# A decoder step on one core: the sample's queries, choice and picks begin earlier in the prompt's input projection

## The chip, the cores and the metric

One Trainium2 chip, one of its cores. The time is in device microseconds (us), from launch to end of one execution of the whole program. The engines are TensorE (PE, its weight loads PEld), VectorE (DVE), ScalarE (ACT), GpSimd (POOL) and SyncE (SP); the last one computes nothing here and issues DMAs. The trace gives TensorE's granted clock as a share of 2.4 GHz: 1.00 is 2.4 GHz, 0.50 is 1.2 GHz.

## The reference: what is computed

One step of a one-layer decoder, for a prompt of 1024 new tokens and, apart from it, for a "sample": 8 sequences with 8 new tokens each, 64 tokens in all. All numbers are float32, the model width is 1024.

```
h   = rmsnorm(x) * (1 + scale) + shift
mq, mk, mv, mo, mi, mf, sq, sk, sv = split(h @ w_in)      # 7 parts of 512 columns, and the gates mi, mf
x   = x + gate_a * (concat(mlstm(mq, mk, mv, mi, mf) * sigmoid(mo), stick_breaking(sq, sk, sv)) @ w_out)
hf  = rmsnorm(x) * (1 + scale_f) + shift_f
qry = hf @ w_query                                        # 8 heads, two halves of 128 each
sa, sb = qry halves @ sub_keys_a.T, sub_keys_b.T          # 128 scores each, per head
experts, gates = top 16 of (top 16 of sa + top 16 of sb)  # per token and head, 128 experts in all
y   = x + gate_f * sum_k gates_k * gelu(expert_u[k] . hf) * expert_v[k]
```

Every token thus picks 128 of the 16384 rows of two tables (`expert_u`, `expert_v`), 4 KB a row.

## The kernel before, in words

The program is a row of phases with a barrier between them: the sample's projection, its mLSTM and its attention, then `prompt_projection`, then `prompt_mix`, `routing` and `apply` for the prompt. The change touches `prompt_projection` alone. This phase does two things side by side.

**The prompt's projection.** The 1024 tokens are 8 tiles of 128, and `w_in` is taken in 7 sweeps of 512 columns, so there are 56 products, s = 0 to 55, with sweep n = s // 8 and tile k = s % 8. A product is 16 matmul instructions into one of four PSUM buffers `ps_p`; product s can start once the buffer of product s - 4 was read. Who reads it depends on the sweep:

- s = 0 to 15 (queries and keys): `head_norm`, ScalarE and VectorE together
- s = 16 to 23 (the output gate `mo`): `out_gate` on VectorE clamps PSUM into `og` (L998) and so frees the buffer (`read_dve`), ScalarE takes the exponential (L890), and `out_gate_end` on VectorE adds 1, takes the reciprocal and multiplies (L1004, L1006, L1009)
- s = 24 to 55: `keep`, a copy by ScalarE alone (L896), which frees the buffer (`read_act`)

SyncE stores each result from a ring of six `stage` buffers (L697, 256 KB each) and loads the next sweep's weights (`load_w`, L683, 2 MB) at the second product of a sweep.

**The sample's experts.** The 64 tokens stand twice on the 128 partitions; the upper half does heads 0 to 3, the lower half heads 4 to 7. For 8 heads TensorE makes a query (`query`, L825, one per product from product `Q_AT`) and, one product later, its scores (`score`, L836). ScalarE copies both to SBUF. Then VectorE chooses: `choose` is a generator of pieces, which `beside` the projection are taken one by one. There are 8 pieces that each take the best 16 of one row of 128 scores, one piece that forms the 50 candidate pairs of each head, and 4 pieces (`TOPS` = 13 in all) that take the best 16 pairs of a head. What is left of the generator (the subtract-and-reduce of L2252 and L2255 that finds the expert numbers, and the gates) is done at product `PICK_AT` together with `keep_choice`, which signals `made`.

On `made` GpSimd begins 128 indirect gathers (L751) of one row per partition, 128 x 4 KB each: 64 from `expert_u`, then 64 from `expert_v`. They go through a ring of six buffers `room`; a gather waits until the VectorE operation six before it is done (`used`). VectorE's order is written out by hand, by product:

```
if PICK_AT < s:
    due = min((s - PICK_AT) * 5, PICKS)      # PICKS = 64
    while dots < due:
        dot_pick(dots)                       # L1088, waits for its gather
        dots += 1
```

These lines stand behind `out_gate(s)`, `beside(s)` and `out_gate_end(s)` of the same s. The 64 dot products go to `dot`; at product `SUM_AT` ScalarE, after its own copy `keep(s)`, waits for all 64 (`used` >= `PICKS`) and takes the gelu (L952). SyncE waits for the same at s = `SUM_AT` + 1. Then `sum_pick` (L1099, L1101) adds up the 64 rows of `expert_v`, again five per product; a DMA folds the two halves (L753), and `y_sample` is stored (L735). The phase ends when all stores and this one have landed.

VectorE also has the prompt's mLSTM gates between the products (`G_AT` = 8 and on): among them `gates_kept(0)` at s = 12 (L1038), for which TensorE waits in `turn_gates(1)`, and `gates_cols` at s = `K_AT` + 1 (L1065). `K_AT` = `Q_AT` + `NQ` + 1, with `NQ` = 8.

Of the kernel before, what the change touches and what calls it, by code (L numbers as in the profile page):

```python
# [597 lines left out]


def prompt_projection(nc, io, sem, pool_dma_sem, mod_d, mix_d, sq_d, x1_d, ident, sel_head, shift_p, gain_p, cols, bm_rows, carry_all, **_):  # L600

    SWEEPS, NST, RING, NQ = 7, 6, 6, 8
# [1 line left out]
    HALF = PH // 2  # L606
    ASKED = [h for pair in zip(range(HALF), range(HALF, PH)) for h in pair]
    PICKS = HALF * TK
    G_AT, R_AT, Q_AT, C_AT = 8, 3, 9, 14
    K_AT = Q_AT + NQ + 1  # L610
    PICK_AT, SUM_AT = 23, 37
    with ExitStack() as ctx:
        sb = lambda n, s, d=F32: ctx.enter_context(nc.sbuf_tensor(n, s, d))
        ps = lambda n, s, d=F32: ctx.enter_context(nc.psum_tensor(n, s, d))
# [340 lines left out]
        def _(dve):  # L955
# [8 lines left out]
            def norm(k):  # L964
                b = k % 2
                dve.wait_ge(x_in[b], 16 * (k // 2 + 1))
                if k >= 2:
                    dve.wait_ge(h_turned, k - 1)
                dve.tensor_tensor_reduce(h[:, b, :], x[:, b, :], x[:, b, :], 1.0, 0.0, ALU.mult, ALU.add, ssq[:, b:b + 1]).then_inc(ssq_done, 1)
                dve.wait_ge(rstd_done, k + 1)  # L970
                dve.drain()
                dve.tensor_scalar(h[:, b, :], x[:, b, :], rstd[:, b:b + 1], None, ALU.mult).then_inc(h_done, 1)
                dve.drain()
                dve.sem_inc(x_free, 1)

            def keep_turned(k):
                dve.wait_ge(h_turned, k + 1)
                for j in range(KD // 2, KD):
                    t = dve.tensor_scalar(hT[:, k, j, :], ps_t[:, j, :], gain_p[:, j:j + 1], shift_p[:, j:j + 1], ALU.mult, ALU.add)
                t.then_inc(hT_dve, 1)  # L980

            def head_norm(s):
                b, g = s % 2, (sq_g, sk_g)[s // NT]
                dve.wait_ge(head_a, 2 * s + 1)
                dve.tensor_reduce(ssh[:, b, :], square[:, b, :].rearrange("p (h d) -> p h d", h=HS), AX.X, ALU.add).then_inc(head_v, 1)
                if s >= NST:
                    dve.wait_ge(stored[s % NST], 16 * (s // NST))
                dve.wait_ge(head_a, 2 * s + 2)
                v = stage[:, s % NST, :].rearrange("p (h d) -> p h d", h=HS)
                dve.tensor_tensor(v, ps_p[s % 4][:, :].rearrange("p (h d) -> p h d", h=HS),  # L990
                                  rsh[:, b, :].unsqueeze(2).broadcast_to([P, HS, DS]), ALU.mult).then_inc(read_dve, 1)
                dve.drain()
                dve.tensor_tensor(stage[:, s % NST, :], stage[:, s % NST, :], g[:, :], ALU.mult).then_inc(staged_dve, 1)

            def out_gate(s):
                dve.wait_ge(proj, s + 1)
                dve.drain()
                dve.tensor_scalar(og[:, :], ps_p[s % 4][:, :], -80.0, None, ALU.max).then_inc(og_v, 1)  # L998
                dve.drain()
                dve.sem_inc(read_dve, 1)  # L1000

            def out_gate_end(s):
                dve.wait_ge(og_a, s - 2 * NT + 1)
                dve.tensor_scalar(og[:, :], og[:, :], 1.0, None, ALU.add)  # L1004
                dve.drain()
                dve.reciprocal(og[:, :], og[:, :])  # L1006
                dve.wait_ge(stored[s % NST], 16 * (s // NST))
                dve.drain()
                dve.tensor_tensor(stage[:, s % NST, :], og[:, :], hm_g[:, :], ALU.mult).then_inc(staged_dve, 1)  # L1009
# [69 lines left out]
            def keep_choice():  # L1079
                dve.tensor_copy(ids[:, :], c.found_i[:, 0:PICKS])  # L1080
                dve.tensor_copy(gates[:, :], c.gates[:, 0:HALF, :].rearrange("p h k -> p (h k)"))
                dve.drain()  # L1082
                dve.sem_inc(made, 1)

            def dot_pick(m):
                dve.wait_ge(room_in[m % RING], 16 * (m // RING + 1))
                dve.drain()
                dve.tensor_tensor_reduce(junk[:, :], room[:, m % RING, :], hs[:, :], 1.0, 0.0, ALU.mult, ALU.add,  # L1088
                                         dot[:, m:m + 1]).then_inc(used, 1)

            def sum_pick(j):
                m = PICKS + j
                if j == 0:
                    dve.wait_ge(acted, 1)
                    dve.tensor_tensor(dot[:, :], dot[:, :], gates[:, :], ALU.mult)
                dve.wait_ge(room_in[m % RING], 16 * (m // RING + 1))
                dve.drain()
                if j == 0:
                    dve.tensor_scalar(acc[:, :], room[:, m % RING, :], dot[:, 0:1], None, ALU.mult).then_inc(used, 1)  # L1099
                else:  # L1100
                    dve.scalar_tensor_tensor(out=acc[:, :], in0=room[:, m % RING, :], scalar=dot[:, j:j + 1], in1=acc[:, :],  # L1101
                                             op0=ALU.mult, op1=ALU.add).then_inc(used, 1)
# [3 lines left out]
            TOPS = NQ + 1 + HALF  # L1106
            took, dots, sums = 0, 0, 0

            def beside(s):
                if s == R_AT:  # L1110
                    sample_norm()
                if s == R_AT + 1:
                    sample_scale()
                if s == G_AT:
                    gates_bias()
                if s == G_AT + 1:
                    gates_cap()
                if s == G_AT + 2:
                    gates_log()
                if s == G_AT + 4:  # L1120
                    gates_kept(0)
                if s == G_AT + 5:
                    gates_kept(1)
                if s == G_AT + 6:
                    gates_scan()
                if s == G_AT + 7:
                    gates_kinds()
                if s == K_AT + 1:
                    gates_cols()
# [5 lines left out]
            for s, (n, k) in enumerate(steps):  # L1135
                if n == 0:
                    if k + 1 < NT:
                        keep_turned(k + 1)
                    if k + 2 < NT:
                        norm(k + 2)  # L1140
                if s == R_AT - 1:
                    dve.wait_ge(sub_t, 1)
                    dve.tensor_copy(sub[:, :, :], ps_x[:, 0:2 * NK].rearrange("p (a n) -> p a n", a=2)).then_inc(sub_c, 1)
                if n < 2:
                    head_norm(s)
                elif n == 2:
                    out_gate(s)
                beside(s)
                if C_AT <= s < PICK_AT:
                    due = min((s - C_AT + 1) * 3 // 2, TOPS)  # L1150
                    while took < due:
                        next(pieces)
                        took += 1
                if s == PICK_AT:
                    for _ in pieces:
                        pass
                    keep_choice()
                if n == 2:
                    out_gate_end(s)
                if PICK_AT < s:  # L1160
                    due = min((s - PICK_AT) * 5, PICKS)
                    while dots < due:
                        dot_pick(dots)
                        dots += 1
                if SUM_AT < s:
                    due = min((s - SUM_AT) * 5, PICKS)
                    while sums < due:
                        sum_pick(sums)
                        sums += 1
# [1869 lines left out]
```

## Time and profile before

| | us |
|---|---|
| median of 3 runs | 3889.66 |
| lowest and highest of them | 3880.55, 3897.40 |
| the profiled execution, its own time | 3898.19 |
| its span in the trace | 3896.0 |
| first and last start of a matmul of the 56 products | 378.0, 843.0 |
| first instruction of the next phase | 867.1 |
| TensorE busy over the whole span | 3470.3 (89%) |
| VectorE busy over the whole span | 2760.8 (71%) |

The phase of the change is an eighth of the span. How to read what follows: times are counted from the span's start; "idle before" names what an engine waited for before the row's first instruction; xN is the number of instructions merged into a row. A busy TensorE is one that has matmuls under way.

### The profile page before, as it was taken

To read this page: it belongs to the slowest core of one execution; us is meant where nothing else is said; L and a number is where in the kernel's file an instruction comes from. 1 tells how busy PE (TensorE), PEld (TensorE's weight loads), DVE (VectorE), ACT (ScalarE), POOL (GpSimd) and SP (SyncE) were. 2 spreads that over 40 slices of the span, in tenths; PEclk is the share of its full clock that TensorE was granted. 3 is DMA by queue.
4 is the path that set the end of the run, shared out by engine and by line. 5 is a ranking of instruction groups with operands and counts; after the bars stand their busy time and mean duration, and the time that the engine had idled before them with its cause. 6 is when DMAs were issued, how large, how long until landed. Compare 5 with 4: busy or idle time off the path is not lost. (4 is left out here: it accounts for less than half of the span.)

```text
span 3896.0 us, 39844 instructions
## 1 busy us (share of the span) xinstructions
PE 3470.3 (89%) x13263; PEld 1951.3 (50%) x13263; DVE 2760.8 (71%) x5206; ACT 923.4 (24%) x1887; POOL 1541.0 (40%) x1341
## 2 busy tenths in 40 slices
PE   8677999978889878887489999999999999999995
PEld 3443554335555568887444444444444444444442
DVE  1352447764566637889748889788888888877777
ACT  0042210004556503556511111111111111111110
POOL 1210003750000001111147775666666666566664
PEclk9787999986888889998689999999999999999998
DMA  9654325983111156664299999999999999899997
GB/s 353 250 216 140 120 87 210 378 307 132 42 41 41 20 191 226 256 223 174 89 343 372 376 373 363 380 388 386 375 352 393 388 390 378 341 394 392 384 366 259
DMA packets 350972, 1060.49 MB, mean 272 GB/s; under 512 B 31616, under 2 KB 90288, under 8 KB 344880
## 3 DMA queue, kind: packets, MB, share of 16 engines
q0 software_dynamic: 175936, 664.89, 44.7%
q1 hardware_dynamic: 174832, 393.05, 27.6%
q8 instruction: 107, 1.75, 0.2%
q14 instruction: 97, 0.79, 0.1%
HBM read 992.26 MB, written 65.31 MB: 271 GB/s over the span
## 5 line engine op out<-in xcount | busy, mean ns | idle before, releaser
L2821 PE MATMUL psH<-XT,e_uT 128*128 128x512 f32 x2048 | 933.1, 597 | 11.0 <-ACT e_uT L2858 11.0
L2834 PE MATMUL psY<-e_v,e_W 128*128 128x512 f32 x2048 | 881.5, 592 | 0.0
L2769 POOL DMA_INDIRECT pick_u<-in_expert_u,ids x512 | 672.2, 1313 | 394.2 <-DVE pick_dot L2935 291.3
L2951 DVE SCALAR_TENSOR_TENSOR acc<-pick_v,pick_w,acc 128x1024 f32<-128x1024 f32 x508 | 652.6, 1285 | 164.7 <-DMA pick_v<-in_expert_v,ids 125.2
L2777 POOL DMA_INDIRECT pick_v<-in_expert_v,ids x512 | 573.0, 1119 | 235.2 <-issue 142.9
L2935 DVE CUSTOM_DVE_ANT_0 e_junk<-pick_u,x_rows 128x1024 bf16<-128x1024 f32 x512 | 624.6, 1220 | 22.3 <-DMA pick_u<-in_expert_u,ids 10.7
L2834 PEld LDWEIGHTS psY<-e_v,e_W 128*128 128x128 f32 x2048 | 389.1, 190 | 489.8 <-issue 489.8
L2821 PEld LDWEIGHTS psH<-XT,e_uT 128*128 128x128 f32 x2048 | 371.9, 192 | 383.7 <-issue 369.8
L781 PE MATMUL ps_p<-w_in_sb,hT 128*128 128x512 f32 x896 | 393.9, 599 | 9.3 <-ACT stage L896 9.3
L2858 ACT ACTIVATE e_uT<-psU 128x512 f32<-128x512 f32 x256 | 152.3, 596 | 734.8 <-PE psU L2813 734.7
L781 PEld LDWEIGHTS ps_p<-w_in_sb,hT 128*128 128x128 f32 x896 | 170.8, 192 | 218.4 <-issue 208.3
L2480 PE MATMUL psG<-hot_a,hot_b 128*128 128x128 f32 x1024 | 159.8, 322 | 95.2 <-ACT hot_a L2530 95.1
L2813 PEld LDWEIGHTS psU<-ident,e_u 128*128 128x128 f32 x1024 | 129.7, 143 | 158.1 <-issue 135.3
L2396 POOL MEMSET r_halves<- 128x1 f32 x1 | 0.1, 99 | 521.0 <-POOLq L104 521.0
L2480 PEld LDWEIGHTS psG<-hot_a,hot_b 128*128 128x128 f32 x1024 | 149.9, 233 | 103.4 <-ACT hot_a L2530 103.4
L751 POOL DMA_INDIRECT room<-in_expert_u,s_ids x64 | 81.5, 1274 | 294.4 <-DVEq L1082 268.7
L2862 ACT ACTIVATE pick_dot<-pick_dot 128x8 f32<-128x8 f32 x64 | 13.2, 206 | 778.7 <-DVE pick_dot L2935 778.6
L2813 PE MATMUL psU<-ident,e_u 128*128 128x128 f32 x1024 | 155.9, 276 | 21.5 <-DMA e_u<-in_expert_u 21.5
L2530 ACT ACTIVATE hot_a<-hot_a,kT 128x128 f32<-128x128 f32 x512 | 156.0, 389 | 65.3 <-DVE hot_a L2604 65.3
L1590 DVE TENSOR_SCALAR zb<-psZ,sb_bias_sb 128x128 f32<-128x128 f32 (+7 forms) x64 | 52.3, 818 | 153.8 <-PE psZ L1378 151.6
L2412 POOL TENSOR_TENSOR r_aways<-r_cand_e,r_posf 128x800 f32<-128x800 f32 x40 | 64.8, 1619 | 239.6 <-DVE r_posf L2240 239.3
L2900 DVE TENSOR_TENSOR e_W<-e_W,e_g 128x512 f32<-128x512 f32 x128 | 88.0, 688 | 68.3 <-ACT e_W L2879 68.0
(579 smaller groups left out, 4145.4 us busy)
## 6 DMA issues: line engine op xcount, KB each, us to landing
w_query_sb<-in_w_query SPq DMA_DIRECT2D x32, 2048.0 KB, 8.2
e_u<-in_expert_u SPq DMA_DIRECT2D x128, 512.0 KB, 7.2
e_v<-in_expert_v SPq DMA_DIRECT2D x128, 512.0 KB, 9.6
G_d<-G_stage SPq DMA_DIRECT2D x16, 2048.0 KB, 11.2
e_g<-G_d SPq DMA_DIRECT2D x16, 2048.0 KB
w_ada<-in_w_ada POOLq DMA_DIRECT2D x16, 1024.0 KB, 12.8
h_w_in<-in_w_in SPq DMA_DIRECT2D x7, 2048.0 KB, 15.6
w_in_sb<-in_w_in SPq DMA_DIRECT2D x7, 2048.0 KB, 16.5
```

What stands on the lines that cost most here:

```text
L781: m = pe.matmul(ps_p[s % 4][:, :], hT[:, k, j, :], w[:, n % 2, j, :], start=j == 0, stop=j == KD - 1)
L2480: m = pe.matmul(psG[:, i % 2, t, :], ob[:, i % NO, t, :], oa[:, i % NO, t, :], start=True, stop=True)
L2530: m = act.activation(oa[:, i % NO, t, :], oa[:, i % NO, t, :], ACT.Copy, scale=kT[:, d % 2, 2, n * GT + t:n * GT + t + 1])
L2769: pool.indirect_dma_start(gu[:, i % NGU, :], None, io["expert_u"][0], bass.IndirectOffsetOnAxis(ids[:, q % 2, j:j + 1], 0)).then_inc(pu_in ...
L2777: pool.indirect_dma_start(gv[:, i % NGV, :], None, io["expert_v"][0], bass.IndirectOffsetOnAxis(ids[:, q % 2, j:j + 1], 0)).then_inc(pv_in ...
L2813: t = pe.transpose(psU[:, half, j * P:(j + 1) * P], u[:, a % NU, c * P:(c + 1) * P], ident[:, :])
L2821: m = pe.matmul(psH[a % 2][:, :], uT[:, a % 2, j, :], XT[:, j, :], start=j == 0, stop=j == KD - 1)
L2834: m = pe.matmul(psY[i % NY][:, :], W[:, (b * NBK + t) % NW, k * P:(k + 1) * P], v[:, t, half_cols(half)], start=t == 0, stop=t == NBK - 1)
L2858: act.activation(uT[:, a % 2, 4 * half:4 * half + 4, :], psU[:, half, :].rearrange("p (j e) -> p j e", e=P), ACT.Copy).then_inc(u_kept, 1)
L2900: dve.tensor_tensor(w, w, g[:, :, a % NBK, :], ALU.mult).then_inc(weighed, 1)
L2935: dve.tensor_tensor_reduce(junk[:, :], gu[:, i % NGU, :], xg[:, :], 1.0, 0.0, ALU.mult, ALU.add, dot[:, i // PB % 2, i % PB:i % PB + 1]).t ...
L2951: dve.scalar_tensor_tensor(out=sums_q, in0=gv[:, i % NGV, :], scalar=wgt[:, m % 2, o:o + 1], in1=sums_q, op0=ALU.mult, op1=ALU.add).then_i ...
```

## The change

Three kinds of constants move, all in `prompt_projection`. `Q_AT` goes from 9 to 8, so the queries come after products 8 to 15 and the scores after products 9 to 16; `K_AT` follows from 18 to 17, and the loads of `w_query` follow too. `C_AT`, where the choice begins, goes from 14 to 11. `PICK_AT` goes from 23 to 19 and `SUM_AT` from 37 to 33. The count of choice pieces due at product s changes from three per two products to one per product up to s = 16, then all that is left of the first nine and two more for each further product.

```diff
-    G_AT, R_AT, Q_AT, C_AT = 8, 3, 9, 14
+    G_AT, R_AT, Q_AT, C_AT = 8, 3, 8, 11
     K_AT = Q_AT + NQ + 1
-    PICK_AT, SUM_AT = 23, 37
+    PICK_AT, SUM_AT = 19, 33
...
                 if C_AT <= s < PICK_AT:
-                    due = min((s - C_AT + 1) * 3 // 2, TOPS)
+                    due = s - C_AT + 1 if s <= Q_AT + NQ else min(NQ + 1 + 2 * (s - Q_AT - NQ), TOPS)
                     while took < due:
                         next(pieces)
                         took += 1
```

No instruction is added or removed; the engines' orders change.

## Rows read from the trace of the kernel before

**Rows 1.** Busy time by stretch: instructions in brackets, then clock, DMA share, GB/s

```profile
500.00:520.00 20.00, 15.31 (x55) 10.72 (x54) 3.26 (x5) 1.67 (x5) 0.00 (x0) 0.66 0.14 38
578.00:631.00 53.00, 53.00 (x125) 23.58 (x125) 47.77 (x111) 5.23 (x9) 0.00 (x0) 1.00 0.08 30
631.00:745.00 114.00, 105.20 (x246) 46.26 (x244) 83.46 (x132) 8.78 (x15) 86.56 (x69) 0.98 0.98 376
640.00:720.00 80.00, 80.00 (x188) 35.44 (x187) 55.50 (x90) 7.85 (x12) 59.55 (x47) 1.00 1.01 399
740.00:760.00 20.00, 14.54 (x29) 6.41 (x30) 12.79 (x17) 2.80 (x6) 12.77 (x12) 0.75 1.00 352
```

**Rows 2.** TensorE in order of time: start, length, instruction, idle before

```profile
477.69 0.65 PE L836 MATMUL ps_g<-s_sub_T,s_qT 128*64 128x128 f32 x4
478.27 3.79 PE L825 MATMUL ps_x<-hsT,room 128*128 128x64 f32 x32
481.89 7.08 PE L781 MATMUL ps_p<-w_in_sb,hT 128*128 128x512 f32 x16
...
505.76 1.87 PE L791 MATMUL ps_t<-ident,gt 128*4 128x128 f32 x8 [4.69 <-DVE gate_rows L1038]
...
578.00 158.20 PE L781 MATMUL ps_p<-w_in_sb,hT 128*128 128x512 f32 x368
745.46 98.57 PE L781 MATMUL ps_p<-w_in_sb,hT 128*128 128x512 f32 x224 [9.25 <-ACT stage L896]
```

**Rows 3.** ScalarE and SyncE in order of time

```profile
636.12 0.43 SPq L683 DMA_DIRECT2D w_in_sb<-in_w_in  x1
744.67 0.26 ACT L952 ACTIVATE s_dot<-s_dot 128x64 f32<-128x64 f32 x1 [33.99 <-DVE s_dot L1088]
```

**Rows 4.** VectorE in order of time, products 18 to 23

```profile
578.77 0.29 DVE L2198 MAX8 s_va<-s_scores 128x8 f32<-128x128 f32 x1
...
580.64 0.43 DVE L1004 TENSOR_SCALAR og<-og 128x512 f32<-128x512 f32 x1
...
586.18 1.23 DVE L1065 COPY cols<-ps_t 128x1024 f32<-128x1024 f32 x1
...
587.41 0.28 DVE L2198 MAX8 s_va<-s_scores 128x8 f32<-128x128 f32 x1
...
592.10 0.43 DVE L1004 TENSOR_SCALAR og<-og 128x512 f32<-128x512 f32 x1
...
596.81 0.69 DVE L998 TENSOR_SCALAR og<-ps_p 128x512 f32<-128x512 f32 x1
597.63 0.21 DVE L2198 MAX8 s_ts<-s_cand 128x8 f32<-128x50 f32 x1
...
599.09 0.43 DVE L1004 TENSOR_SCALAR og<-og 128x512 f32<-128x512 f32 x1
...
620.22 0.18 DVE L2250 TENSOR_SCALAR s_posf<-s_pos 128x16 f32<-128x16 uint32 x1
...
631.11 0.43 DVE L1004 TENSOR_SCALAR og<-og 128x512 f32<-128x512 f32 x1
```

**Rows 5.** The gathers on GpSimd, and VectorE's dot products

```profile
631.28 1.06 POOL L751 DMA_INDIRECT room<-in_expert_u,s_ids  x1 [268.74 <-DVEq L1082]
...
675.84 1.23 DVE L1088 CUSTOM_DVE_ANT_0 s_pick_junk<-room,hs 128x1024 bf16<-128x1024 f32 x1 [0.64 <-DMA room<-in_expert_u,s_ids]
...
742.03 1.23 DVE L1088 CUSTOM_DVE_ANT_0 s_pick_junk<-room,hs 128x1024 bf16<-128x1024 f32 x1 [0.32 <-DMA room<-in_expert_u,s_ids]
...
743.40 1.23 DVE L1088 CUSTOM_DVE_ANT_0 s_pick_junk<-room,hs 128x1024 bf16<-128x1024 f32 x1
```

**Rows 6.** The phase's end, and the next phase's first instruction

```profile
851.17 2.66 DVE L1101 SCALAR_TENSOR_TENSOR xs<-room,s_dot,xs 128x1024 f32<-128x1024 f32 x2 [1.44 <-DMA room<-in_expert_v,s_ids]
...
857.70 1.22 DVE L1175 TENSOR_TENSOR xs<-xs,x 64x1024 f32<-64x1024 f32 x1 [3.86 <-DMA xs<-xs]
...
860.23 0.51 SPq L735 DMA_DIRECT2D out_y_sample<-x  x1
...
867.10 0.90 SPq L1239 DMA_DIRECT2D lz<-out_k_prompt  x2
```

## The prediction

> **What bounds the kernel now.** I read the page first: TensorE is busy for 89% of the span, and the chain that ended last lies in the later phases. A barrier stands at the phase's end, so what counts is how far the next phase's first instruction moves from 867.10 [rows 6]; everything behind it should move by the same amount. Then I cut the phase into stretches and read each engine in order of time.
>
> From 578.00 to 736.2 TensorE runs 368 instructions, 23 products (s = 19 to 41), without a gap: 158.20 / 23 = 6.88 us a product [rows 2]. Product s therefore starts at 578.00 + 6.88 (s - 19). At product 42 it stands still for 9.25 us, for ScalarE's copy [rows 2]. ScalarE had copied product 37 and then waited 33.99 us for the 64 dot products, until 744.67 [rows 3]; the buffers of products 38 to 41 filled, and product 42 found none. The dot products come at the pace of the gathers, which began at 631.28 [rows 5]. In 640 to 720 the DMA engines are busy all the time and move 399 GB/s; before 631 their share was 0.08 [rows 1]. TensorE ends its products at 745.46 + 98.57 = 844.0 [rows 2], but the last sum ends at 853.8, the fold's result is there at 857.7, the sample's store is issued at 860.23, and the next phase starts 6.87 us later [rows 6]. So now the gathers set the phase's end, and TensorE has about 15 us to spare: 860.2 against 844.0 and about 1 us for its last copy and store.
>
> **The change, part by part.**
>
> *Queries, scores, kinds.* A score is 0.58 us and a query 3.62 (differences of starts, [rows 2]). All 8 of each still lie before product 19, as does the turn of the kinds. They are the same instructions in another order, so product 19 still starts at 578.0. The stall of 4.69 us before 505.76 [rows 2] is TensorE waiting for the copy of the gates at s = 12, which VectorE does behind product 12; neither moves. A query's 1 MB load is issued one product earlier with DMA far from full, and costs nothing. If it came late, each us would be one of TensorE.
>
> *Choice.* VectorE's prices: one piece of 128 scores 580.64 - 578.77 = 1.87; the end of a gate step and the next clamp 586.18 - 580.64 = 5.54, of which the clamp is 0.82 (597.63 - 596.81) and the end 4.71; the kinds' copy 1.23; the pair piece 592.10 - 587.41 - 1.87 = 2.82; a piece of 50 pairs 1.46; the rest at `PICK_AT` with `keep_choice` 631.11 - 620.22 = 10.89 [rows 4]. After the change: product 17 ends at 569.0 (product 18 starts behind it and the turn of the kinds, about 2 us, at 571). Clamp 17 to 569.9; at s = 17 five pieces, 2 x 1.87 + 2.82 + 2 x 1.46 = 9.5, to 579.4; gate end and clamp 18 to 584.9; kinds' copy and two pieces 4.3, to 589.2; gate end and clamp 19 to 594.8; the rest, to 605.7. The first gather is issued at about 605.8, not at 631.28: 25.5 us earlier, a little less than four products (27.5).
>
> *Dot products among the gate steps: the new cost.* Before, dots began at s = 24, behind the last gate step. Now five dots lie behind each of s = 20 to 23, in VectorE's order ahead of the next clamp, for which TensorE waits four products later. A dot costs 743.40 - 742.03 = 1.37 when its row is there [rows 5], five 6.8; with a gate step 12.4 us a product against TensorE's 6.88. The ring of six has filled by then, so the rows are there. Gate end 19 reaches 610.4; clamp 20 is done at 611.3, product 24 would start at 612.4: just in time. Then gate end and five dots, clamp 21 done at 623.6, clamp 22 at 636.0, clamp 23 at 648.3. Product 25 (grid 619.3) stalls 4.3 us; product 26 starts at 636.0, product 27 at 648.3. Product 28 needs only a copy by ScalarE and follows.
>
> The clock: after the 4.69 us stall it was 0.66 on average over 500 to 520, after the 9.25 us one 0.75 over 740 to 760 [rows 1], so it fell to 1.2 GHz in both. The second cost 98.57 - 14 x 6.88 = 2.3 us [rows 2]. Bounds for the three resumed products: nothing, or all of each at 1.2 GHz, 13.75 us. I take 2.3 each; the first two hide in the wait for the next clamp. Product 28 then starts at 648.3 + 6.9 + 2.3 = 657.5 (655.2 to 664.9) against 639.9 before, and product 38 at 726.3 (724.0 to 733.7) against 708.7.
>
> *The end of the dots.* Twenty dots are done at 659.8. From 653.5 on, when SyncE gets past the store of product 23 and issues the weights that before went at 636.12 [rows 3], the DMA is full. Left at that point: 43 gathers of 0.524 MB, two weight loads of 2.1 MB, 11 stores of 0.26 MB, 29.6 MB. At the 399 GB/s of 640 to 720 that is 74 us, at the 376 of the whole stretch 79 [rows 1]: the last dot at 729.5 or 734, with 1.5 us from landing to its end. I take 729.5, as the ramp at the start of that stretch is in the 376. The lower bound is VectorE's own pace, 659.8 + 44 x 1.37 = 720. The Trainium skill ("DMA: Bandwidth & Descriptors", Specifications) limits a core's HBM traffic to about 358 GB/s. By that the same bytes take 83 us and the last dot is at 738, which by the steps below would make the kernel 5 us slower rather than faster; the stretch at 399 GB/s speaks against it.
>
> *The stall moves with `SUM_AT`.* ScalarE now copies product 33 and waits, so it is product 38 that finds no buffer. Before, gelu at 744.67 let product 42 start at 745.46, 0.8 later [rows 2, 3]. So product 38 starts at the later of 726.3 and 729.5 + 0.8 = 730.3. It and the 17 behind it take 123.8, and the clock 2.3: TensorE ends at 856.4, against 844.0 before.
>
> *The phase's end.* The sums took 853.8 - 744.67 = 109.2 us from the gelu [rows 3, 6]; now they end at about 839, and the sample's result is ready 6.4 later, at 845. TensorE has become the bound: 856.4, 1 us for copy and store, then `y_sample`'s store at 857.4, 6.87 to the next phase [rows 6]: 864.3. That is 2.8 us less than 867.1. In the order of VectorE the 25.5 us gained by the gathers turn into 12 us lost by TensorE, where only 15 could be hidden.
>
> Against the profiled execution's own 3898.2 this gives 3895.4. The median stands 8.5 lower; taken from it, 3886.9. Three runs lay 17 us apart, so 0.5% (19 us) is about what a measurement can tell from no change.
>
> **The rivals.**
>
> 1. *The gathers don't end earlier.* If VectorE's slow stretch at s = 20 to 23 and the full DMA behind it give the whole lead back, the dots end at 744.6 as before. Then the stall sits at product 38 in place of 42: start 745.4, end 745.4 + 123.8 + 2.3 = 871.5, next phase 879.4, 12 us slower. It decides from a last dot at 732.3 on, where the end equals today's; each us beyond costs one. For it: 729.5 is near this point, and the 376 GB/s lies beyond it. Against it: 20 dots are done by 659.8, while before the 21st began at 675.84 [rows 5].
> 2. *VectorE's pace, not the DMA's, sets the dots.* With a full ring at 659.8 they end at 720 and gelu is early; product 38 starts when TensorE gets there, at 724 if the clock stays up. End 847.8, next phase 855.7, 11 us faster. Against it: in 631 to 745 the DMA was full and VectorE busy only 83 of 114 us [rows 1].
> 3. *The clamps aren't late.* If dots wait little and TensorE's grid holds, the dots end 25.5 earlier, at 719.1; product 38 starts at 719.9, end 846.0, next phase 853.9, 13 us faster. It would need VectorE to do 12.4 us of work in 6.9, or the order to be other than I read it.
>
> None of them reaches 19 us. Only rival 3 with the DMA at 399 GB/s from the first gather on would: 64 gathers, two weight loads and 15 stores are 41.7 MB, 105 us from 605.8, the last dot at 712, product 38 at 713 and the next phase at 847, 20 us faster.
>
> **How the numbers follow.** The forecast has 0.6, rival 1 0.17, rival 2 0.13, rival 3 0.1. The forecast's own ends: product 38 between 724.8 and 734 makes -10 to +1 us, 3880 to 3891, before the spread of a median. With it, and reaching to the rivals at -13 and +12: 3875 to 3901. Within 0.5%: 0.88. Faster beyond it 0.05, slower 0.07, which are rivals 3 and 1 with the spread of the runs on top.
>
> **What would show it.** The first gather near 606 (choice). TensorE idle before products 25, 26 and 27, released by `og` L998, 3 to 5.5 us each, 12 us apart, with a clock below 1 there (dots among gate steps). ScalarE's gelu near 729.5 (DMA), a last TensorE stall of about 4 us released by the copy L896. Last sum near 839, well ahead of the last product, near 856 (the bound changes). The prediction is wrong if the gelu comes after 735 or before 722, if there is no stall at products 25 to 27, or if the stall at s = 12 grows because VectorE comes to it late.

## The result: 0.26% slower, and the profile after

| | kernel before | changed kernel |
|---|---|---|
| median of 20 runs, us | 3889.46 | 3898.96 |
| lowest and highest, us | 3876.50, 3903.66 | 3889.08, 3908.67 |
| span of the profiled execution | 3896.0 | 3906.5 |

The ratio is 1.0026, with a 95% interval from 1.0017 to 1.0035. The changed kernel is about 10 us slower. The time lies in the forecast's range, and within the 0.5% that the text called no change; but 20 runs tell 10 us from none, and the forecast of 3 us less had the wrong sign.

In the first profiled execution of the changed kernel product 0 begins at 379.19 in place of 378.11; this 1.1 us comes from before the phase and is taken off where times of the two kernels are set side by side. TensorE in order of time, the changed kernel (start, length, instruction, idle before):

```profile
520.96 9.45 PE L781 MATMUL ps_p<-w_in_sb,hT 128*128 128x512 f32 x16
...
573.49 48.33 PE L781 MATMUL ps_p<-w_in_sb,hT 128*128 128x512 f32 x112
626.87 9.42 PE L781 MATMUL ps_p<-w_in_sb,hT 128*128 128x512 f32 x16 [5.05 <-DVEq L999]
640.17 9.60 PE L781 MATMUL ps_p<-w_in_sb,hT 128*128 128x512 f32 x16 [3.88 <-DVEq L999]
653.12 78.62 PE L781 MATMUL ps_p<-w_in_sb,hT 128*128 128x512 f32 x176 [3.34 <-DVEq L999]
739.47 126.18 PE L781 MATMUL ps_p<-w_in_sb,hT 128*128 128x512 f32 x288 [7.74 <-ACT stage L896]
878.61 1.97 PE L1315 MATMUL psZ<-ident,lz 128*128 128x128 f32 x8 [12.96 <-DMA lz<-out_k_prompt]
```

Where [rows 2] had 23 products without a gap, there are three stalls behind the clamps (L999 is the signal of the buffer that L998 freed), before products 25, 26 and 27. The stall behind ScalarE's copy now comes before product 38, 18 products from the end, and not before product 42, with 14 left. The products end at 739.47 + 126.18 = 865.65, against 844.0.

ScalarE and SyncE in order of time, the changed kernel, against [rows 3] and [rows 6]:

```profile
704.30 0.60 ACT L896 ACTIVATE stage<-ps_p 128x512 f32<-128x512 f32 x1 [6.27 <-PE ps_p L781]
704.92 1.28 ACT L952 ACT_TABLE_LOAD   x1
738.68 0.26 ACT L952 ACTIVATE s_dot<-s_dot 128x64 f32<-128x64 f32 x1 [32.48 <-DVE s_dot L1088]
738.84 2.04 ACT L896 ACTIVATE stage<-ps_p 128x512 f32<-128x512 f32 x4
...
658.72 0.43 SPq L683 DMA_DIRECT2D w_in_sb<-in_w_in  x1
...
866.67 0.51 SPq L735 DMA_DIRECT2D out_y_sample<-x  x1
873.54 0.90 SPq L1239 DMA_DIRECT2D lz<-out_k_prompt  x2
```

The gelu is at 738.68 and was at 744.67, 6.0 us earlier, or 7.1 with the late start of 1.1 us taken off. By that measure the gathers began 23.8 us earlier (608.61 against 631.28). The next phase starts at 873.54, 6.4 us later than before. The last sum is done early, at 847.9, as this row of VectorE shows; the result of the sample waits for the prompt's last store:

```profile
845.21 2.66 DVE L1101 SCALAR_TENSOR_TENSOR xs<-room,s_dot,xs 128x1024 f32<-128x1024 f32 x2 [0.25 <-DMA room<-in_expert_v,s_ids]
```

VectorE at products 20 to 22, the changed kernel:

```profile
613.15 0.69 DVE L998 TENSOR_SCALAR og<-ps_p 128x512 f32<-128x512 f32 x1
614.54 0.43 DVE L1004 TENSOR_SCALAR og<-og 128x512 f32<-128x512 f32 x1 [0.70 <-ACT og L890]
615.04 3.35 DVE L1006 RECIPROCAL og<-og 128x512 f32<-128x512 f32 x1
618.46 0.69 DVE L1009 TENSOR_TENSOR stage<-og,hm_g 128x512 f32<-128x512 f32 x1
619.29 1.23 DVE L1088 CUSTOM_DVE_ANT_0 s_pick_junk<-room,hs 128x1024 bf16<-128x1024 f32 x1
...
626.08 0.69 DVE L998 TENSOR_SCALAR og<-ps_p 128x512 f32<-128x512 f32 x1
627.47 0.43 DVE L1004 TENSOR_SCALAR og<-og 128x512 f32<-128x512 f32 x1 [0.70 <-ACT og L890]
...
639.38 0.69 DVE L998 TENSOR_SCALAR og<-ps_p 128x512 f32<-128x512 f32 x1 [0.46 <-issue]
640.77 0.44 DVE L1004 TENSOR_SCALAR og<-og 128x512 f32<-128x512 f32 x1 [0.70 <-ACT og L890]
```

The clamps are 12.9 and 13.3 us apart, not 12.4: after each clamp VectorE waits 0.70 us for ScalarE's exponential. In the kernel before, a piece of the choice lay in that gap. Busy time by stretch, the changed kernel, against [rows 1]:

```profile
613.00:660.00 47.00, 34.73 (x63) 14.35 (x62) 40.64 (x50) 4.10 (x7) 20.84 (x19) 0.78 0.71 247
658.00:739.00 81.00, 73.73 (x171) 32.26 (x169) 60.83 (x100) 5.79 (x10) 53.17 (x48) 0.96 1.00 379
```

While the gate steps and the dots share VectorE, the DMA moves 247 GB/s. Only behind 658 is it full, at 379.

### The profile page after: what moved, and what is told of

Same layout as the page of the kernel before. It is cut to its first block and busy times, and to the rows that moved or that the text cites. A ratio compares the mean times of both kernels' runs of the same rounds, so it can differ in the third digit from the quotient of the medians.

```text
span 3906.5 us, 39844 instructions
## 1 busy us (share of the span) xinstructions
PE 3487.3 (89%) x13263; PEld 1961.0 (50%) x13263; DVE 2761.4 (71%) x5206; ACT 924.5 (24%) x1887; POOL 1538.6 (39%) x1341
## 5 line engine op out<-in xcount | busy, mean ns | idle before, releaser
L781 PE MATMUL ps_p<-w_in_sb,hT 128*128 128x512 f32 x896 | 403.7, 611 | 20.0 <-DVEq L999 12.3
L2813 PEld LDWEIGHTS psU<-ident,e_u 128*128 128x128 f32 x1024 | 129.6, 142 | 157.5 <-issue 135.0
L751 POOL DMA_INDIRECT room<-in_expert_u,s_ids x64 | 72.3, 1130 | 296.3 <-DVEq L1082 244.9
```

The costliest lines, as they stand in the source:

```text
L781: m = pe.matmul(ps_p[s % 4][:, :], hT[:, k, j, :], w[:, n % 2, j, :], start=j == 0, stop=j == KD - 1)
L2813: t = pe.transpose(psU[:, half, j * P:(j + 1) * P], u[:, a % NU, c * P:(c + 1) * P], ident[:, :])
```

## The experiments

Each profile gives three lengths: from product 0 to the gelu, from the gelu to the next phase's first instruction, and their sum, the phase. The ratio is that of timed runs to the kernel before, with its interval. The expectations give absolute times on the first profile's grid; product 0 itself began at 371 to 379, so the lengths are what to compare.

| kernel | to gelu | gelu to next phase | phase | ratio (95%) |
|---|---|---|---|---|
| before | 366.6 | 122.4 | 489.0 | |
| before, again | 368.6 | 121.9 | 490.5 | 1.0003 (0.9991 to 1.0016) |
| changed | 359.5 | 134.9 | 494.3 | 1.0026 (1.0017 to 1.0035) |
| changed, again | 360.2 | 135.5 | 495.7 | 1.0020 (1.0008 to 1.0031) |
| changed, third | 361.0 | 135.2 | 496.1 | one run |
| SUM_AT 37 | 362.6 | 122.6 | 485.2 | 0.9996 (0.9985 to 1.0008) |
| PICK_AT 23, SUM_AT 37 | 365.5 | 123.2 | 488.7 | 0.9995 (0.9986 to 1.0004) |
| SUM_AT 37, dots held | 362.8 | 120.8 | 483.5 | 0.9999 (0.9987 to 1.0011) |
| SUM_AT 37, one dot | 362.3 | 120.9 | 483.2 | 0.9998 (0.9984 to 1.0013) |
| SUM_AT 34 | 361.5 | 128.1 | 489.6 | 1.0004 (0.9990 to 1.0019) |
| SUM_AT 33, dots held | 362.7 | 134.2 | 496.9 | 1.0017 (1.0006 to 1.0028) |
| changed, early weights | 355.6 | 135.0 | 490.6 | 1.0010 (0.9993 to 1.0026) |
| SUM_AT 37, one dot, early weights | 357.8 | 121.5 | 479.3 | 0.9985 (0.9971 to 1.0000) |
| the same, again | 359.7 | 120.5 | 480.2 | 0.9978 (0.9965 to 0.9992) |

**The gelu's place alone.** `PICK_AT, SUM_AT = 19, 37`, the rest as changed.

```diff
-    PICK_AT, SUM_AT = 19, 33
+    PICK_AT, SUM_AT = 19, 37
```

> The changed kernel with SUM_AT back at 37, so that ScalarE waits for the 64 dot products behind product 37 and no longer behind product 33; the gathers still begin at product 19. Theory (the place of the wait costs): the last dot stays at about 738.7, but TensorE doesn't stand still before product 38 or 42 any more, because product 42 comes only at about 759; the products end near 855 to 857 in place of 865.7, the next phase starts near 863 in place of 873.5. That is about 10 us less than the changed kernel and about 4 less than the kernel before. Rival (the 12 us of late clamps at products 25 to 27 are what makes the kernel slower): the late clamps stay, and the time stays within 3 us of the changed kernel's.

TensorE in order of time, this kernel:

```profile
621.83 8.83 PE L781 MATMUL ps_p<-w_in_sb,hT 128*128 128x512 f32 x16 [5.01 <-DVEq L999]
635.13 8.83 PE L781 MATMUL ps_p<-w_in_sb,hT 128*128 128x512 f32 x16 [4.47 <-DVEq L999]
648.07 201.10 PE L781 MATMUL ps_p<-w_in_sb,hT 128*128 128x512 f32 x464 [4.11 <-DVEq L999]
```

The three late clamps are still there, and behind them 29 products run without a stall. The phase is 9 to 11 us shorter than the changed kernel's three and 4 to 5 shorter than that of the kernel before. The ratio went from 1.0026 to 0.9996, and the two intervals don't meet; from the kernel before the timed runs don't tell it apart. The gelu didn't stay in its place: it came 1.6 to 3.1 us later than in the changed kernel. The slowdown goes with the place of the wait; the rival is out.

**The first half of the change alone.**

```diff
-    PICK_AT, SUM_AT = 19, 33
+    PICK_AT, SUM_AT = 23, 37
```

> The changed kernel with PICK_AT and SUM_AT back at 23 and 37; queries at product 8 and the choice's new pacing stay. Theory: queries and choice are free, the gathers begin at about 631 as before, the time is that of the kernel before within 3 us; if anything 1 us more for the 1.2 GHz that lasts longer in product 13. Rival: the earlier queries or the crowded VectorE at products 17 and 18 carry a cost of their own, then 5 to 10 us slower than before.

Phase 488.7 against 489.0 and 490.5, ratio 0.9995. Earlier queries and the crowded choice cost nothing that shows. The first gather is issued 253.3 us after product 0, as in the kernel before (253.2).

**No dots among the gate steps**, with `SUM_AT` at 37.

```diff
-                    due = min((s - PICK_AT) * 5, PICKS)
+                    due = min((s - PICK_AT) * 5, PICKS) if s >= 24 else 0
```

> As the run with SUM_AT at 37, and no dot product before product 24: the gathers begin at product 19 and fill the six buffers, then wait. Theory: no late clamps, so TensorE isn't stopped at products 25 to 27 (12.3 us of idle time gone), but only six gathers are ahead; last dot at 735 to 741, a stall of 0 to 4 us before product 42, sums end near 847, next phase near 860 to 862, 5 to 7 us less than the kernel before, 11 to 13 less than the changed kernel. Rival (the gathers' early start is worth more than the clamps cost): the last dot falls back to 744 and the time to that of the kernel before.

Held back like this, the dots end as early as with 20 of them done first: 362.8 us to the gelu, against 362.6. Before product 42 TensorE stood still for 4.7 us, a little above the 0 to 4 expected. The phase is 5.5 to 7 us shorter than before, but the timed ratio, 0.9999, doesn't show it.

**One dot at each gate step.**

```diff
-                    due = min((s - PICK_AT) * 5, PICKS)
+                    due = min((s - PICK_AT) * 5, PICKS) if s >= 24 else s - PICK_AT
```

> As the run before it, but one dot product at each of products 20 to 23. VectorE then needs 5.5 + 0.7 + 1.4 = 7.6 us a product against TensorE's 6.87, so the clamps are late by 1 to 2 us in all at most. Theory: ten gathers are under way before product 24 in place of six, the last dot comes 3 to 5 us earlier than with the dots held, at 731 to 736, the next phase starts near 856, 10 us less than the kernel before. Rival: the DMA was not the bound there, and nothing is gained over the held dots.

The clamps behaved better than expected (two waits of 0.2 and 0.3 us). But the gelu came only 0.5 us earlier than with the dots held, not 3 to 5, and the phase is 6 to 7 us shorter than before, not 10. VectorE's rows show where the lead went. With the dots held, the clamps of products 20 to 23 are 6.1 us apart and the fifth dot begins 263.3 us after product 0. Here, with four dots done before product 24, the clamps are 7.5 us apart, 1.37 more, and the fifth dot begins at 263.7. So VectorE set the pace in this stretch, and each early dot pushed back what stood behind it by its own length; in 620 to 630 of this profile the DMA moved only 105 GB/s. This is what the rival said: the DMA was not the bound there.

**The gelu one product later.**

```diff
-    PICK_AT, SUM_AT = 19, 33
+    PICK_AT, SUM_AT = 19, 34
```

> The changed kernel with SUM_AT at 34, one product later. Theory (only the number of products that stand behind the gelu counts): ScalarE waits behind product 34, product 39 is the first without a buffer, it would start at about 738.6 on the changed kernel's grid, and the gelu is at 738.7; so the stall of 7.7 us shrinks to about 1 and the next phase comes 7 to 9 us earlier than in the changed kernel, at the place where SUM_AT = 37 has it. Rival (the gain of SUM_AT = 37 comes from SyncE's stores and loads, which are no longer held behind product 33): one product later gives about a quarter of the gain, 2 to 3 us.

```profile
647.50 84.36 PE L781 MATMUL ps_p<-w_in_sb,hT 128*128 128x512 f32 x192 [4.12 <-DVEq L999]
735.90 119.41 PE L781 MATMUL ps_p<-w_in_sb,hT 128*128 128x512 f32 x272 [4.04 <-ACT stage L896]
```

In these rows of TensorE 17 products stand behind the stall in place of 18, and from the gelu to the next phase there are 128.1 us in place of 135: 6.9 less, one product. The phase is 4.7 to 6.5 us shorter than the changed kernel's. The stall was 4 us and not 1: against the first profile of the changed kernel, from which the expectation was worked out, the gelu came 2.0 us later and TensorE was ready for its product 1.2 earlier. The mechanism held; its size was expected too large, and the phase stayed 4.4 us longer than with `SUM_AT` at 37. The rival's 2 to 3 us is too small.

**No late clamps, gelu still at 33.** The changed kernel with the dots held to product 24.

```diff
-                    due = min((s - PICK_AT) * 5, PICKS)
+                    due = min((s - PICK_AT) * 5, PICKS) if s >= 24 else 0
```

> The changed kernel (SUM_AT at 33) with no dot product before product 24, so that no clamp is late. Theory: the late clamps of the changed kernel cost nothing, since TensorE waits for the gelu afterwards anyway: it now stands still for some 30 us before product 38 in place of 7.7 + 12.3, the gelu comes at 738 to 741, the next phase at the changed kernel's place within 3 us. Rival (late clamps cost 12 us of TensorE's time): about 10 us faster than the changed kernel.

```profile
566.08 137.60 PE L781 MATMUL ps_p<-w_in_sb,hT 128*128 128x512 f32 x320
735.48 125.57 PE L781 MATMUL ps_p<-w_in_sb,hT 128*128 128x512 f32 x288 [31.80 <-ACT stage L896]
```

TensorE's rows here have no stall behind a clamp, and one of 31.80 us before product 38. The phase is 496.9, 0.8 to 2.6 us longer than the changed kernel's three, as the gelu comes 1.7 to 3.2 us later. So the late clamps of the changed kernel, 12.3 us of idle time and 8 more in slow products (9.42 and 9.60 us in place of 6.88, and 78.62 for eleven in place of 75.7), cost it nothing: whatever TensorE loses ahead of product 38 it would have lost there.

**The weights taken out of the full stretch.** SyncE issues the fifth sweep's weights as soon as their buffer is free.

```diff
-                if k == 1 and n + 1 < SWEEPS:
+                if k == 1 and n + 1 < SWEEPS and n != 3:
                     load_w(n + 1)
+                if s == 21:
+                    load_w(4)
```

> The changed kernel with the fifth sweep's weights (2.1 MB) issued by SyncE as soon as product 23 is done, near 615, in place of 658.7, when the DMA engines are two thirds busy in place of full. Theory (bytes at some 380 GB/s set the last dot): gelu 4 to 6 us earlier, 733 to 735, next phase 4 to 6 us earlier than in the changed kernel. Rival (VectorE's or GpSimd's pace sets it): gelu unchanged within 1 us.

ScalarE and SyncE of this kernel, whose lines lie two further down:

```profile
733.56 0.26 ACT L954 ACTIVATE s_dot<-s_dot 128x64 f32<-128x64 f32 x1 [28.69 <-DVE s_dot L1090]
...
613.66 0.38 SPq L683 DMA_DIRECT2D w_in_sb<-in_w_in  x1
```

The 2.1 MB go at 613.66. From product 0 to the gelu it is 355.6 us, 3.9 to 5.4 less than in the changed kernel; 2.1 MB at 379 GB/s are 5.5. The phase is shorter by as much, 3.7 to 5.5 us; the timed ratio, 1.0010, has an interval that reaches both 1 and that of the changed kernel, and doesn't show it.

The bytes are not the only limit of the dots. In this profile and in the three of the changed kernel the 20th dot ends 285.8 to 286.0 us after product 0, and the 44 left are 60.3 us at VectorE's own 1.37 each. The gelu comes 13.3 to 14.9 us later than that in the changed kernel and 9.4 here; in the first profile VectorE waited for 23 of the 44 gathers, here for 16. So the bytes of the full stretch set these waits, and the rest is VectorE's pace. An estimate from these numbers: with VectorE's order as it is, no order of the transfers could bring this gelu forward by more than 13 to 15 us.

**Both repairs together.** `SUM_AT` at 37, one dot at each gate step, the early weights.

> SUM_AT at 37, one dot product at each of products 20 to 23, and the weights issued early. Theory: both gains add up, the last dot 4 to 6 us earlier than with one dot alone, no stall left before product 42, from the first product to the next phase about 478 to 480 us in place of 483.2 with one dot alone and 489.0 in the kernel before; 9 to 11 us less than the kernel before in the whole. Rival: the transfer runs in the way of the first gathers, and less than 2 us is gained.

> The kernel with SUM_AT at 37, one dot product at each of products 20 to 23 and the weights issued early, once more and in more rounds. Theory: 479 to 481 us from the first product to the next phase, 8 to 10 less than the kernel before, and a ratio of 0.9975 to 0.9985 with an interval below 1. Rival: the gain of the phase is lost in later phases, ratio above 0.999.

```profile
567.26 55.20 PE L783 MATMUL ps_p<-w_in_sb,hT 128*128 128x512 f32 x128
622.63 7.13 PE L783 MATMUL ps_p<-w_in_sb,hT 128*128 128x512 f32 x16 [0.17 <-DVEq L1001]
630.10 199.72 PE L783 MATMUL ps_p<-w_in_sb,hT 128*128 128x512 f32 x464 [0.34 <-DVEq L1001]
```

These are TensorE's rows of the second run: from product 18 to the end it waits for half a us. The phase is 479.3 and 480.2 us, 9 to 11 less than before, and the gelu comes 4.5 and 2.6 us earlier than with one dot alone (4 to 6 expected); the ratios are 0.9985 and 0.9978, the second 8.6 us faster than the kernel before with an interval below 1. This is as expected, though the interval reaches 0.9992 and so just touches the rival's ratios. It is the shortest phase here, and the only version that the timed runs show to be faster than the kernel before.

**The two kernels once more.**

> The changed kernel once more, for a second profile. The first profiles differ by 5.3 us between the first product and the next phase's start, but the timed runs by 10. Theory (the phase carries the whole difference, the first profile had it small): 497 to 499 us from the first product to the next phase, against 494.3 in the first profile. Rival (the phase carries 5 us, and the rest is in the later phases or in the spread of the runs): 493 to 496 again, ratio to the kernel before 1.0014 to 1.003.

> The kernel before once more, for a second profile and as a measure of no change. 488 to 490 us from the first product to the next phase (489.0 in the first profile), ratio 0.999 to 1.001.

> The changed kernel a third time, one profile: how far the gelu's place moves from one execution to the next. First product to gelu 359.5 us in the first profile; 358 to 363 expected, and the next phase at a fixed distance behind it, 134 to 135 us.

The phase of the changed kernel is 494.3, 495.7 and 496.1, of the kernel before 489.0 and 490.5: a difference of 5.6 us between the means. The timed difference is 10 us in the first comparison and 8 in the second, with lower ends at 6.6 and 3. The phase's lengths agree with the rival. Whether the missing 2 to 4 us are real and lie in later phases stays open: from the next phase's first instruction to the end the profiles of all these kernels have 3018 to 3033 us, and both ends of that range are profiles of the changed kernel.

## Why the prediction was wrong, step by step

*Queries, scores, kinds, choice.* Right, with 1.7 us missed: the first gather came at 608.6 - 1.1 = 607.5, not 605.8. 1.2 us of that is product 13, which took 9.45 us in place of 8.21, as it ran longer at 1.2 GHz behind the same 4.69 us stall.

*Dots among gate steps.* Right in mechanism: stalls of 5.05, 3.88 and 3.34 us before products 25 to 27, where 4.3 and two of 3 to 5.5 were expected. In the first profile the three resumed products cost 2.5 to 2.9 us each over 6.88, where 2.3 was taken. The price of a step was short by ScalarE's exponential, 0.7 us each. I had taken the gate step from rows in which other work of VectorE covered that wait. Twenty dots ended at 286 us after product 0, not 281.7.

*The end of the dots: the step that failed.* It was put at 729.5, 351.4 us behind product 0. Measured were 359.5, 360.2 and 361.0. In the first profile the 8.1 us are two terms. The weights, and with them the full stretch, came at 658.72 - 379.19 = 279.5 in place of 275.4, 4.1 late, which is about the sum of the two misses above. From there to the gelu it took 80.0 us in place of 76.0: the stretch moved 379 GB/s, not the 399 of the window picked for the sum. The other two profiles have 279.4 and then 80.8 and 81.6. The mean of the whole stretch before, 376, had been in the rows and was set aside because the stretch begins with a ramp. But its end is slow as well, and the window of 399 left that out too. Busy time at that end, in the kernel before:

```profile
720.00:745.00 25.00, 16.20 (x38) 6.84 (x36) 21.02 (x35) 0.33 (x2) 19.82 (x18) 0.89 0.97 359
```

There VectorE is busy for 21.0 of 25 us. At its own pace of 1.37 us a dot it takes 0.524 MB in that time, 383 GB/s, so the two limits lie close together and no single window gives the rate of the whole. The run with the early weights shows that bytes count, for the waits and not for the whole way.

*The stall moves, and the phase's end.* Right: from gelu to next phase the steps give 864.3 - 729.5 = 134.8, and the profiles have 134.9, 135.5 and 135.2. The kernel before has 122. So with `SUM_AT` at 33 the gelu had to come 12 to 13 us earlier than before to break even, and it came 7 to 8 earlier. The text had this point: a last dot at 732.3. With product 0 at its old place it was at 737.6, 5.3 beyond, and the phase was 5.3 longer. This was rival 1's mechanism, with about half its price. The working lay within 3 us of its own turning point and could not bear a sign; the chance of 0.6 for the forecast, against 0.17 for this rival, was too sure.

*The figure of 358 GB/s.* The Trainium skill, "DMA: Bandwidth & Descriptors" (Specifications), limits a core to about 358 GB/s of HBM traffic, half of what a stack has for two cores. By that the last dot came out at 738 and the change at 5 us slower, close to what was measured. This program runs on one core, and the stretch itself ran at 379, above the figure, so the agreement of the sum is that of two misses: a rate too low and a start of the stretch 4 us too early.

*No case reaches 19 us.* Right. Rival 3 is out by the stalls, rival 2 by the 13 us and more that the gelu came behind VectorE's own pace.

## What to carry to other kernels

A wait written into an engine's order has two sides: what it waits for, and how much work stands behind it. Moving both by four products put 27.5 us of TensorE's work behind the wait. Some 15 us of that could hide where TensorE had been early, so the thing waited for had to come 12 to 13 us earlier to break even; it came 7 to 8 earlier. Before moving such a point, write the end as the larger of two chains ("gelu + 18 products" and "gelu + sums") and look how far the estimate is from the crossing. If it is nearer than the estimate's own error, no sign should be forecast.

When a transfer-bound chain is started earlier, what counts is the bytes moved ahead of the full stretch: a store order that holds 2 MB of weights back until the DMA is full cost 4 to 5 us here.

## What the runs showed of the hardware

- The same stall of 4.69 us in the same place left product 13 of the changed kernel at 9.45 us in one profile and at 8.28 in two others; in these two, product 0 had taken 9.71 in place of 8.67, and the two products together came to 18.0 to 18.1 us each time. Product 25 took 9.42 us in the first execution and 8.83 in the other two. What a stretch at 1.2 GHz costs behind the same stall thus varied by 0.6 to 1.2 us.
- A full DMA moved 376 GB/s over 631 to 745 of the kernel before, 399 over 640 to 720 and 359 over 720 to 745 within it, and 379 over 81 us of the changed kernel. Windows of one execution differ by up to 11%, and 5% is 4 us here.
- The kernel before differed by 1.5 us in this phase between two profiles, the changed kernel by 1.8 among three, while whole runs of one kernel lie 20 to 27 us apart. The 1.5 us are products 0 and 13, 16.9 us together in the first profile and 18.4 in the second. A change of 5 us is seen in the phase's own length long before it is seen in the time.
